# Splitting the rows of the cached keys and values into two transfers of half the columns

**Trace summary.** The page is one execution under the profiler, slowest core; times in us unless marked ns, Lnnn a source line. Parts: engine busy times, 40 slices in busy tenths (PEclk is TensorE's granted clock), DMA queues, the critical chain, the costliest instruction groups (busy, mean ns, idle before and its releaser), DMA issues. The chain is left out here.

```text
span 3617.7 us, 63048 instructions
## 1 busy us (share of the span) xinstructions
PE 3336.7 (92%) x25000; PEld 2915.1 (81%) x25000; DVE 1595.2 (44%) x2913; ACT 1125.3 (31%) x2343; POOL 254.4 (7%) x338
## 2 busy tenths in 40 slices
PE   8997699798999999997899889999888999999997
PEld 7886577587999999996789766666677999999996
DVE  5427477463333333335231276676543333333334
ACT  4215355443211112113222155555533121121111
POOL 2310000032000000004000000000022000000003
PEclk9999799899999999999899999999989999999999
DMA  5436599443111111112554399899553111111112
GB/s 173 123 125 187 177 352 337 162 145 106 35 35 58 36 45 35 35 46 88 146 174 132 134 347 339 304 329 334 200 183 110 45 35 35 57 46 35 35 36 98
DMA packets 398384, 493.21 MB, mean 136 GB/s; under 512 B 68464, under 2 KB 250256, under 8 KB 398032
## 3 DMA queue, kind: packets, MB, share of 16 engines
q1 hardware_dynamic: 398176, 490.35, 40.7%
HBM read 407.10 MB, written 84.10 MB: 136 GB/s over the span
## 5 line engine op out<-in xcount | busy, mean ns | idle before, releaser
L2562 DVE TENSOR_TENSOR f_gated<-f_gated,f_up 128x384 f32<-128x384 f32 x132 | 73.1, 554 | 734.2 <-ACT f_gated L2492 734.2
L2586 DVE TENSOR_TENSOR f_y<-f_y,f_down 128x512 f32<-128x512 f32 x396 | 269.4, 686 | 229.5 <-PE f_down L2681 229.5
L2668 PE MATMUL f_gate<-m_ht_hi,f_w_hi 128*128 128x384 f32 x1056 | 355.0, 336 | 12.1 <-DVE f_w_lo L2613 12.1
L2668 PE MATMUL f_gate<-m_ht_lo,f_w_hi 128*128 128x384 f32 x1056 | 354.3, 336 | 0.0
L2668 PE MATMUL f_gate<-m_ht_hi,f_w_lo 128*128 128x384 f32 x1056 | 354.3, 336 | 0.0
L2668 PE MATMUL f_up<-m_ht_hi,f_w_lo 128*128 128x384 f32 x1056 | 352.7, 334 | 0.0
L2668 PE MATMUL f_up<-m_ht_hi,f_w_hi 128*128 128x384 f32 x1056 | 352.7, 334 | 0.0
L2668 PE MATMUL f_up<-m_ht_lo,f_w_hi 128*128 128x384 f32 x1056 | 352.7, 334 | 0.0
L2681 PE MATMUL f_down<-f_wo_hi,f_act_hi 128*128 128x512 f32 x792 | 313.1, 395 | 10.6 <-DVE f_y L2586 9.3
L2681 PE MATMUL f_down<-f_wo_lo,f_act_hi 128*128 128x512 f32 x792 | 309.7, 391 | 0.0
L2681 PE MATMUL f_down<-f_wo_hi,f_act_lo 128*128 128x512 f32 x792 | 309.4, 391 | 0.0
(11 more groups left out here) (404 smaller groups left out, 6804.5 us busy)
## 6 DMA issues: line engine op xcount, KB each, us to landing
jc_kc<-in_cache_c_k SPq DMA_DIRECT2D x64, 1024.0 KB, 10.8
jc_vc<-in_cache_c_v SPq DMA_DIRECT2D x64, 1024.0 KB, 8.8
jb_kc<-in_cache_b_k SPq DMA_DIRECT2D x32, 1024.0 KB, 11.8
jb_vc<-in_cache_b_v SPq DMA_DIRECT2D x32, 1024.0 KB, 9.1
m_raw<-in_w_ffn_in SPq DMA_DIRECT2D x44, 512.0 KB
f_raw<-in_w_ffn_in SPq DMA_DIRECT2D x44, 512.0 KB
f_raw_o<-in_w_ffn_out SPq DMA_DIRECT2D x22, 1024.0 KB, 6.1
m_raw<-x SPq DMA_DIRECT2D x18, 512.0 KB, 4.1
```

The source lines that it names most:

```text
L2562: dve.tensor_tensor(prod[:, b], silu[:, b], up[:, q, 0:gw], ALU.mult).then_inc(prod_done, 1)
L2586: dve.tensor_tensor(part, part, down[:, half, :], ALU.add).then_inc(added, 1)
L2668: last = pe.matmul(acc[:, q, 0:gw], a[:, s, k, u, :], b[:, k, token], start=(k == 0 and j == 0), stop=(k == KT - 1 and j == 2))
```

**Old kernel.**

| | before |
|---|---|
| time, median of 3 runs | 3624.5 us (3622.27 to 3626.77) |
| the profiled execution | 3619.44 us, span 3617.7 us |
| PE (TensorE matmul) busy | 3336.7 us, 92% of the span |
| DVE (VectorE) busy | 1595.2 us, 44% |
| ACT (ScalarE) busy | 1125.3 us, 31% |
| DMA over the span | 493.21 MB, mean 136 GB/s |
| `jc` loads of keys and of values | 64 and 64 transfers of 1024 KB |
| `jb` loads of keys and of values | 32 and 32 transfers of 1024 KB |

**Task.**

```python
def _mixer_c_sample(h, pos, c_k, c_v, c_logf, w_in, b_f, w_out):
    b, t, _ = h.shape
    past = c_k.shape[1]
    q, k, v, logf = _c_project(h, w_in, b_f)
    logf_all = jnp.concatenate([c_logf.astype(jnp.float32), logf], axis=1)
    c_all = jnp.cumsum(logf_all, axis=1)
    k_all = jnp.concatenate([c_k, k], axis=1)
    v_all = jnp.concatenate([c_v, v], axis=1)
    kpos = jnp.concatenate([jnp.arange(past, dtype=jnp.int32), pos])
    o = _fox_attend(q, k_all, v_all, c_all[:, past:], c_all, pos, kpos)
    return o.reshape(b, t, C_W) @ w_out, (k, v, logf)
```

**Patch.** Each load of a part of the keys or values (1 MB: four rows of 512 columns for each of 128 partitions) becomes two loads of 256 columns each, one behind the other on the same queue. Both count on the part's semaphore, so its readers wait for 32 for each use of the part where they waited for 16.

```diff
@@ load_keys
                 for x in range(parts):
-                    sp.dma_start(kc[:, u % 2, 1 + per * x:1 + per * (x + 1)],
-                                 k_cache[stream_of(u), x * span:(x + 1) * span, columns_of(u)].rearrange(
-                                     "(t p) c -> p t c", p=P)).then_inc(kc_loaded[u % 2 * parts + x], 16)
+                    keys_x = k_cache[stream_of(u), x * span:(x + 1) * span, columns_of(u)].rearrange("(t p) c -> p t c", p=P)
+                    for half in (slice(0, width // 2), slice(width // 2, width)):
+                        sp.dma_start(kc[:, u % 2, 1 + per * x:1 + per * (x + 1), half],
+                                     keys_x[:, :, half]).then_inc(kc_loaded[u % 2 * parts + x], 16)
@@ load_values
                 for x in range(parts):
-                    sp.dma_start(vc[:, x], v_cache[stream_of(u), x * span:(x + 1) * span, columns_of(u)].rearrange(
-                        "(t p) c -> p t c", p=P)).then_inc(vc_loaded[x], 16)
+                    values_x = v_cache[stream_of(u), x * span:(x + 1) * span, columns_of(u)].rearrange("(t p) c -> p t c", p=P)
+                    for half in (slice(0, width // 2), slice(width // 2, width)):
+                        sp.dma_start(vc[:, x, :, half], values_x[:, :, half]).then_inc(vc_loaded[x], 16)
@@ attend_sample
-                        pe.wait_ge(vc_loaded[t // per], 16 * (u + 1))
+                        pe.wait_ge(vc_loaded[t // per], 32 * (u + 1))
@@ turn_keys
-                    dve.wait_ge(kc_loaded[u % 2 * parts + t // per], 16 * (u // 2 + 1))
+                    dve.wait_ge(kc_loaded[u % 2 * parts + t // per], 32 * (u // 2 + 1))
```

**After the run.** New time over old: 1.0029, so close to no change.

The change made the kernel slower by a little: 3631.44 us beside 3622.26 us (medians of 18 runs each), a ratio of 1.0029 with a 95% interval of 1.0019 to 1.0039, which is 7 to 14 us. The forecast was 25 us. The runs of the changed kernel spread more (3625.4 to 3647.57 us) than those of the kernel before (3617.37 to 3631.17 us).

A forecast was written before the change was run, and what follows sets the result against it. It took TensorE and the DMA engines, both almost full in the joint attentions, as able to set a stage's length. Terms of 16 us (long stage), 5 us (short) and 4 us (unfillable idle) summed to 25 us: 3,649 us, range 3,622 to 3,685.

The forecast's parts named there:

- the packet costs 12 ns beside its bytes: Keys and values loads in both joint attentions: each added packet costs 12 ns, read from a line through two mixtures of sizes.
- 49 + 25 us of work: Added packets' time on all DMA engines: 49 us in the long joint attention (65,536 packets), 25 us in the short one.
- the engines had 5 to 6% to spare: Joint attentions: DMA has 6% spare (33 us) in the long stage, 5% in the short's full part; the rest lengthens them.
- the charge of 16 + 5 us: Slowdown left after spare DMA time: 16 us in the long joint attention, 5 us in the short one.
- idle engine time beside the buffer waits can't all be filled: The load queue also waits for PE to free buffers, so not all idle DMA time can be filled: 4 us added.
- The strongest way to no slowdown: Joint attentions: early-issued loads absorb later landings, or a packet costs far under 12 ns; stays 3,625 us, no-change chance 0.27.

**Why the prediction was wrong.**

It forecast the direction and the price of a packet rightly, and looked for the loss in the wrong place. The changed kernel took 0.29% more (0.19 to 0.39%), some 10 us; 25 us were forecast.

**The cause of the outcome.** Rows of 1 KB make the time, not the number of transfers: with 1 KB rows in as many 1 MB transfers as before the kernel took 3631.13 us, as the change did (3631.44), and with 2 KB rows in four times as many transfers 3617.82 us, against 3622 before. The profiles show the loss in TensorE's waits for its own instructions, and in the lower clock behind some of these waits. The program of the joint attentions is unrolled, and TensorE fetches it in packets of 16 KB through the DMA engines that carry the keys and values. In two profiles with 2 KB rows (the kernel before, and four times as many transfers) the waits that end just behind such a packet are 23.3 and 22.9 us. In three with 1 KB rows (the change, the old number of transfers, and the change with its stores on GpSimd's queue) they are 28.7, 30.8 and 29.6 us. The time at 1.2 GHz in the place of 2.4 that begins at such a wait is 10.2 us in each of the two, and 17.1, 20.5 and 23.9 us in the three. So the extra waits are 6.6 us in the mean, and 10 us more at half the clock lose about 5 us (an estimate): together 12 of the 14 us by which the two stages, from their first load of keys to the last product with values, were longer in these profiles (851 against 837 us). Each profile is one execution, and the three with 1 KB rows lie 2 to 10 us above their medians; the medians lie 7 to 9 us above the kernel before on the same chip.

**That the packet costs 12 ns beside its bytes: right.** The line through two mixtures of sizes gave 12 ns; the profiles show 12.9 ns per added packet over the whole span, and 90.2 ns for a 2 KB packet beside 51.1 ns for a 1 KB packet. By these records the engines did get 49 + 25 us of work more. By the rates of unbroken loading, 386 GB/s with 2 KB rows and 348 with 1 KB rows, two 1 KB packets cost 9 ns more than one of 2 KB, so 38 + 19 us (an estimate): records overlap.

**That the engines had 5 to 6% to spare, so that the rest lengthens the stages: wrong, and the step that failed.** Of 49 us of added packets in the long stage it took off 33 us, 6% of 550, as spare time, charged the rest, 16 us, and 5 us for the short stage. It took the DMA share for a degree of filling. The share sums the times of packets, and they overlap: in 100 us stretches in the middle of the stages it reads 1.00 to 1.08 after the change. The rate is the better gauge. In 6 us of unbroken loading the engines moved 386 GB/s with 2 KB rows, and the long stage took 311 to 341, 85% in the mean: 15% of 550 us, some 80 us (an estimate), were free in that stage and not 33. There was room for the added work, and most of it vanished into time in which SyncE's queue had waited for free buffers: 157 us of such waits in the long stage became 47. TensorE's wait for values in the long stage of the changed kernel was 1.0 us, so the charge of 16 + 5 us did not fall due: the time that was lost came another way, by the instruction waits, for which the sum has no term. Where the engines do run out, it looks different: with rows of 512 B the rate stayed at 281 to 287 GB/s, PE waited 32.6 us for values in the long stage, and the kernel took 96 us more.

**That idle engine time beside the buffer waits can't all be filled, 4 us: not what happened.** I held on to a form of this at first, that the loss comes where keys, values or stores arrive too late. The changed kernel's profile has such waits, 7.6 us of VectorE for two stores. With the stores on a queue of their own nothing waited for them, and the time stayed at 3630.72 us. With the prompt's later queries and keys not loaded, the engines had time to spare and everything arrived at least 7 us ahead in the steady part; yet 1 KB rows then cost 21 us (3628.07 against 3607.14 us). In that pair the instruction waits differ by 19 us (36.5 against 17.3), in profiles whose spans differ by 33.7 us.

**The strongest way to no slowdown, that later landings are absorbed:** it was right about nearly all landings, and overlooked that the DMA engines have another customer. With the queue limited to three transfers of 512 KB, the 1 KB kernel with fewer loads went from 3628.07 to 3615.99 us, and its instruction waits from 36.5 to 16.7 us, while keys and values arrived later than without the limit. So in that kernel a limit on the loads under way took most of the loss away. The Trainium skill, Runtime: NRT & Kernel Launch, section Instruction fetch mechanics, says that an engine's program comes in 16 KiB blocks on a DMA queue of its own and that the cost of crossing a block is mostly hidden. The trace agrees on the size and the queue. In the kernel before 65 of 88 such packets have no wait of over 0.15 us behind them; the other 23 cost 23 us, so mostly hidden is not free here.

**What stays open.** Why smaller rows, or a deeper queue of them, delay an instruction packet: the records have no time at which it was asked for. They do show that it comes later on average. Seven of these kernels and the one with 512 B rows give TensorE the same instructions, so the place in its program at which a packet starts can be compared. Against the earliest of the eight profiles it starts 1.8 us late in the mean with 2 KB rows, before and with four times the transfers, 2.0 to 2.2 us with 1 KB rows, 1.4 and 1.9 us in the pair with fewer loads, and 0.7 us with 512 B rows. Neither the size of the rows nor the time in the queue explains this alone. With 512 B rows the instruction waits were only 4.6 us. With 2 KB rows in four times as many transfers a load landed 6 us after its issue in the place of 9 to 11, and the instruction waits stayed (22.9 us). The Trainium skill, DMA: Bandwidth & Descriptors, section Queues, rings and completion order, says that an engine turns between queues at each packet, and by packet it means a group of descriptors. By that alone the depth of the other queue beyond one such packet would not matter; in the pair with the long and the short queue the waits fell with the depth. Of the full change I have no run that takes away the instruction waits alone, so its two shares (waits, lower clock) are read from profiles. A short queue was not tried with all loads, nor with 2 KB rows.

**What to carry to other kernels.**

When DMA work grows in a stage, ask who else uses the engines: an unrolled program is itself loaded through them (88 packets of 16 KB in these two stages), and a wait of TensorE marked "issue" amid equal matmuls, with an instruction packet in the same stretch, is the sign. Read the room of the DMA engines from GB/s against the rate in unbroken loading, not from the share. For rows, do not cut them without need: 2 KB rows beat 1 KB rows here whether they came in 1 MB or in 256 KB transfers, and 512 B rows were far behind (longer rows were not tried). A limit on the transfers under way can help more than an earlier issue, as it did by 12 us in the kernel with fewer loads.

**What the runs showed of the hardware.**

- The time of a packet is 90.2 ns at 2 KB, 51.1 ns at 1 KB and some 32 ns at 512 B (means in the long stage, the last in the run with 512 B rows). The unbroken rate is 386 GB/s with 2 KB rows and 348 with 1 KB rows (6 us each); with 512 B rows and the queue hardly ever waiting it is 281 and 287 in stretches of 100 us.
- An instruction packet of 16 KB takes 1.10 us (mean of 61 before, 1.11 after), and where TensorE waits for more than 1 us behind one it goes on 1.2 to 1.6 us after the packet's end in nearly all cases.
- Leaving out 1.5 MB of 11 MB per unit made the kernel with 2 KB rows 12 us faster (0.9968 of the time), though inside the stages TensorE had not waited for a load of cached keys or values: its instruction waits fell from 23.3 to 17.3 us and its time at 1.2 GHz from 30.7 to 17.0 us.
